# Gate stage of a decoder trunk: the last gate piece moved ahead of the square sums, the next head's first copies moved ahead of a store's wait, and two feature stores moved to SyncE

**Profiler page.** One profiled execution on the slowest core, in us unless ns is written; L12 is line 12 of the kernel. 1 busy time (PEld: TensorE's weight loads), 2 busy tenths in 40 slices (PEclk: granted clock), 3 DMA queues, 4 the chain that ended last, 5 costly groups with the idle time before them and its releaser, 6 DMA issues. The chain is left out here.

```text
span 3030.0 us, 46684 instructions
## 1 busy us (share of the span) xinstructions
PE 2789.8 (92%) x17082; PEld 2559.6 (84%) x17082; DVE 1292.4 (43%) x3010; ACT 836.5 (28%) x1559; POOL 413.6 (14%) x560
## 2 busy tenths in 40 slices
PE   6999998999997898878949999899999999999998
PEld 5888998988987666664638888699989999999998
DVE  7555412443443576324526666445343331233321
ACT  4221111012111344333526656422132220011110
POOL 2121000222221433227710000000000000000000
PEclk8999999999998899988969999999999999999999
DMA  3222223123232676568640112333211113211132
GB/s 130 89 82 68 67 87 127 70 97 109 82 112 64 205 209 200 151 172 229 197 102 26 50 50 73 128 116 144 94 50 42 48 49 110 91 42 42 42 106 87
DMA packets 194206, 305.99 MB, mean 101 GB/s; under 512 B 41423, under 2 KB 147086, under 8 KB 191942
## 3 DMA queue, kind: packets, MB, share of 16 engines
q1 hardware_dynamic: 155394, 221.13, 23.3%
q0 software_dynamic: 20400, 63.59, 6.0%
q10 hardware_dynamic: 18260, 19.36, 2.0%
HBM read 238.73 MB, written 78.24 MB: 105 GB/s over the span
## 5 line engine op out<-in xcount | busy, mean ns | idle before, releaser
L2636 PE MATMUL tr_ps<-tr_act_in_r,tr_w_hi 128*128 128x364 f32 (+1 forms) x2496 | 488.0, 331 | 0.0
L2636 PEld LDWEIGHTS tr_ps<-tr_act_in_r,tr_w_hi 128*128 128x128 f32 x2496 | 429.6, 190 | 0.0
L2636 PE MATMUL tr_ps<-tr_wide_r,tr_w_hi 128*128 128x364 f32 (+1 forms) x1632 | 315.8, 329 | 0.0
L2636 PE MATMUL tr_ps<-tr_act_in_r,tr_w_r 128*128 128x364 f32 (+1 forms) x1248 | 278.6, 332 | 14.0 <-DVE tr_act_in_r L2877 6.9
L2636 PEld LDWEIGHTS tr_ps<-tr_wide_r,tr_w_hi 128*128 128x128 f32 x1632 | 277.4, 188 | 0.0
L2636 PEld LDWEIGHTS tr_ps<-tr_act_in_r,tr_w_r 128*128 128x128 f32 x1248 | 219.7, 190 | 15.4 <-issue 15.4
L63 PE MATMUL hg_ps<-tokens_hi,gw_lo 128*128 128x364 f32 (+1 forms) x576 | 197.3, 343 | 21.3 <-ACT hg_g_stage L2267 8.8
L64 PE MATMUL hg_ps<-tokens_r,gw_hi 128*128 128x364 f32 (+1 forms) x576 | 193.0, 335 | 0.0
L65 PE MATMUL hg_ps<-tokens_hi,gw_hi 128*128 128x364 f32 (+1 forms) x576 | 192.9, 335 | 0.0
L2636 PE MATMUL tr_ps<-tr_wide_r,tr_w_r 128*128 128x364 f32 (+1 forms) x816 | 180.1, 329 | 3.3 <-DVE tr_wide_r L2832 3.3
L2728 ACT ACTIVATE tr_w_hi<-tr_w 128x1024 fp32r<-128x1024 f32 (+2 forms) x76 | 88.6, 1166 | 311.8 <-DMA tr_w<-w_down_in 184.7
(11 more groups left out here) (513 smaller groups left out, 5215.5 us busy)
## 6 DMA issues: line engine op xcount, KB each, us to landing
cc_pages<-cache_in SPq DMA_DIRECT2D x256, 128.0 KB, 3.1
tr_w<-w_gate_up_in SPq DMA_DIRECT2D x44, 512.0 KB, 3.4
sa_v_pages<-cache_in POOLq DMA_DIRECT2D x256, 64.0 KB, 2.6
proj_feat<-hg_g_stage POOLq DMA_DIRECT2D x24, 544.0 KB, 3.8
tr_act_in<-proj_feat SPq DMA_DIRECT2D x24, 544.0 KB, 5.2
gw<-w_gates_in SPq DMA_DIRECT2D x24, 512.0 KB, 4.0
sa_k_pages<-cache_in SPq DMA_DIRECT2D x192, 64.0 KB, 2.8
tr_w<-w_down_in SPq DMA_DIRECT2D x16, 704.0 KB, 4.0
```

Source lines behind the costliest of these rows:

```text
L2636: last = pe.matmul(ps[:, 3 * bs + c, 0:z - a], wp, xp[:, k, a:z], start=(k == 0 and n == 0), stop=(k == len(tiles) - 1 and n == 2))
```

**Starting point.**

| | us |
|---|---|
| median of 3 runs | 3038.42 |
| lowest and highest | 3037.74, 3042.3 |
| span of the profiled execution | 3030.0 |
| PE busy in it | 2789.8 (92%) |
| DVE, ACT, POOL busy | 1292.4, 836.5, 413.6 |
| mean granted TensorE clock | 0.953 |

**Task.**

```
(hq, hf, hi, hg, su, nq, ..., ga, gb, gc) = split(rms_norm(x) @ w_in)
...
log_f = logaddexp(log(max(lb, LB_FLOOR)), log1p(-lb) + log_sigmoid(hf))
k_in  = (1 - lb) * sigmoid(-hf)
o, s  = hgrn2_scan(silu(hq), log_f, k_in, hi, s0)          # 4 heads of 128
o_a   = rms_norm(o, hg_out_norm) * silu(hg)
...
m = sigmoid(ga) * (o_a @ wb[0]) + sigmoid(gb) * (o_b @ wb[1]) + sigmoid(gc) * (o_c @ wb[2])
```

**Change tried.** Six edits belong together. (1) In the project stage SP, not POOL, stores the last two feature chunks, and their completion is counted on a semaphore `last_feat` that outlives the stage; SP waits for it in the gate stage, ahead of the first `raw` loads. (2) SP loads two chunks of gate weights in the project stage, so chunk 1 is there when the gate stage begins. (3) PE computes piece 17 ahead of the square sums in all heads but the last. (4) ACT copies piece 17 right after the squares, ahead of the square root. (5) After the state stores, and ahead of the wait for the output, ACT does the next head's forget sigmoids and copies of pieces 0 and 1. (6) SP loads also the next head's chunk 1 at the end of a head, ahead of the next head's `raw` rows. The last head is written out behind the loop on PE and ACT.

```diff
-            sp.dma_start(gates.w[:, 0], first_gate).then_inc(gate_in, 16)
+            for s in range(2):
+                sp.dma_start(gates.w[:, s], w_gates[s]).then_inc(gate_in, 16)
...
             sp.wait_ge(S["h_stored"], 32)
+            for s in range(2):
+                sp.wait_ge(f_copied_a, NF + s + 1)
+                sp.wait_ge(f_copied_v, NF + s + 1)
+                sp.dma_start(feat_out[(NF - 2 + s) * P:(NF - 1 + s) * P, :], stage[:, s]).then_inc(gates.last_feat, 16)
...
-            with pool.Fori(0, NF // 2) as i:
+            with pool.Fori(0, NF // 2 - 1) as i:
...
-            act.wait_ge(gate_in, 16)
+            act.wait_ge(gate_in, 32)
...
-        gw_in, g_out = [new_sem("hg_gw_in0"), new_sem("hg_gw_in1")], [new_sem("hg_g_out0"), new_sem("hg_g_out1")]
+        gw_in, g_out = [new_sem("hg_gw_in0"), new_sem("hg_gw_in1", 16)], [new_sem("hg_g_out0"), new_sem("hg_g_out1")]
...
+            sp.wait_ge(gates.last_feat, 32)
...
-                for m in range(1, CHUNKS + more):
+                for m in range(2, CHUNKS + more):
                     load_gate_weights(h, m)
             with sp.Fori(0, NHG - 1) as h:
-                head(h, 1)
+                head(h, 2)
             ahead_weights.load(sp, *ahead_in)
             head(NHG - 1, 0)
...
+            def forget_gates(h):
+                act.wait_ge(S["raw_in"], h * 48 + 48)
                 act.wait_ge(S["sig_used"], h * 4 + 1)
                 act.activation(sig[:, 0], raw[:, 1], ACT.Sigmoid).then_inc(S["sig_done1"], 1)
                 act.activation(sig[:, 1], raw[:, 1], ACT.Sigmoid, scale=-1.0).then_inc(S["sig_done1"], 1)
+
+            def head(h, more):
...
-                copy_gates(h, 0, AT_START + LEVELS)
+                copy_gates(h, 2, AT_START + LEVELS)
...
+                if more:
+                    copy_gates(h, LAST, LAST + 1)
                 act.wait_ge(S["var_set"], h + 1)
                 act.activation(rstd[:], rstd[:], ACT.Sqrt).then_inc(S["root"], 1)
-                copy_gates(h, 3 * CHUNKS - 1, 3 * CHUNKS)
+                if not more:
+                    copy_gates(h, LAST, LAST + 1)
...
+                if more:
+                    forget_gates(h + 1)
+                    copy_gates(h + 1, 0, 2)
                 act.wait_ge(S["out_set"], h + 1)
                 act.dma_start(out_t[bass.ds(h * P, P), :], o[:]).then_inc(S["stored"], 16)
...
+                if more:
+                    gate_pieces(h, 3 * CHUNKS - 1, 3 * CHUNKS)
                 pe.wait_ge(S["sq_done"], h * 3 + 3)
                 pe.wait_ge(S["o_copied"], h + 2)
                 for n, (a, z) in enumerate(COLS):
                     last = pe.matmul(ps[:, (3, 4, 2)[n], 0:z - a], ones[:], rstd[:, a:z], start=True, stop=True)
                 last.then_inc(S["ssq_mm"], 1)
-                gate_pieces(h, 3 * CHUNKS - 1, 3 * CHUNKS)
+                if not more:
+                    gate_pieces(h, 3 * CHUNKS - 1, 3 * CHUNKS)
```

More of the change, by code:

```diff
@@ L68, with __init__ @@
 class GateWeights:
-    def __init__(self, nc, ctx):
+    def __init__(self, nc, ctx, new_sem):
+        self.last_feat = new_sem("last_feat")
         self.token_hi = ctx.enter_context(nc.sbuf_tensor("wt_hi", [P, 2, KD, TOK_CHUNK], R32))
@@ L97, in stage_semaphores, with project_stage @@
     nc.all_engine_barrier()
-def project_stage(nc, gates, first_gate, x_t, g_mix, x, x_lo, x_hi, w_feat, w_tok, feat_out, tok_out, a_re, a_im, log_dt, b_in, c_in, d_in, h0_in, ident_in, s5_rows, h_prompt, h_sample):
+def project_stage(nc, gates, w_gates, x_t, g_mix, x, x_lo, x_hi, w_feat, w_tok, feat_out, tok_out, a_re, a_im, log_dt, b_in, c_in, d_in, h0_in, ident_in, s5_rows, h_prompt, h_sample):
     NQ = 4
@@ L2267, in copy_gates @@
                     act.activation(g_stage[:, s, a:z], ps[:, 5 + c, 0:z - a], ACT.Copy).then_inc(g_copied, 1)
-            with act.Fori(0, NHG) as h:
-                act.wait_ge(S["raw_in"], (h + 1) * 48)
+            LAST = 3 * CHUNKS - 1
+            def forget_gates(h):
+                act.wait_ge(S["raw_in"], h * 48 + 48)
                 act.wait_ge(S["sig_used"], h * 4 + 1)
@@ L2285, in _ @@
                         act.activation(k_rows[0:SB * ST, NTL], ps[0:SB * ST, 2, 0:P], ACT.Copy).then_inc(S["rows_copied"], 1)
-                copy_gates(h, AT_START + LEVELS, 3 * CHUNKS - 1)
+                copy_gates(h, AT_START + LEVELS, LAST)
                 act.wait_ge(S["o_mm"], h + 2)
@@ L2295, in _ @@
                 act.dma_start(state_s[:, bass.ds(h, 1)].rearrange("b o d v -> (o d) b v"), s_new[:]).then_inc(S["state_stored"], 16)
+                if more:
+                    forget_gates(h + 1)
+                    copy_gates(h + 1, 0, 2)
                 act.wait_ge(S["out_set"], h + 1)
                 act.dma_start(out_t[bass.ds(h * P, P), :], o[:]).then_inc(S["stored"], 16)
+            forget_gates(0)
+            copy_gates(0, 0, 2)
+            with act.Fori(0, NHG - 1) as h:
+                head(h, True)
+            head(NHG - 1, False)
         @block.tensor
@@ L2311, in gate_pieces, with head @@
                     done.then_inc(g_mm, 1)
-            with pe.Fori(0, NHG) as h:
+            def head(h, more):
                 gate_pieces(h, 0, AT_START)
@@ L2367, in _ @@
                 last.then_inc(S["ssq_mm"], 1)
-                gate_pieces(h, 3 * CHUNKS - 1, 3 * CHUNKS)
+                if not more:
+                    gate_pieces(h, 3 * CHUNKS - 1, 3 * CHUNKS)
+            with pe.Fori(0, NHG - 1) as h:
+                head(h, True)
+            head(NHG - 1, False)
         @block.vector
@@ L2994, in build_program @@
             x_hi = ctx.enter_context(nc.sbuf_tensor("tokens_hi", [P, KD, T], R32))
-            gates = GateWeights(nc, ctx)
-            project_stage(nc, gates, i["w_gates"][0], i["x_t"], i["g_mix"], x, x_lo, x_hi, i["w_feat"], i["w_tok"], feat, tok, i["s5_a_re"], i["s5_a_im"], i["s5_log_dt"], i["s5_b"], i["s5_c"], i["s5_d"],
+            gates = GateWeights(nc, ctx, new_sem)
+            project_stage(nc, gates, i["w_gates"], i["x_t"], i["g_mix"], x, x_lo, x_hi, i["w_feat"], i["w_tok"], feat, tok, i["s5_a_re"], i["s5_a_im"], i["s5_log_dt"], i["s5_b"], i["s5_c"], i["s5_d"],
                           i["s5_h0"], i["ident"], s5_rows, o["s5_p"], o["s5_s"])
```

**Effect.** The kernel now needs 0.76% less time.

The changed kernel took 3016.53 us (median of 4 runs, 3007.34 to 3019.02) beside 3038.08 for the kernel before on the same chip (4 runs, 3035.19 to 3042.30): a ratio of 0.9924, 95% interval 0.9907 to 0.9941, so faster by 0.6 to 0.9%. The forecast was 3010.0 with the range 3004 to 3021. The time lies in the range, and the gain is 21.6 us by the medians where 28.5 were forecast. The profiled execution took 3015.71 us, of which its span is 3014.2.

The account below looks back on a forecast made before the run. PE, busy 92% of the span, was taken as the bound. Head 0's 10.5, two transitions of 8.0 and the third's 2.0 sum to 28.5 us: span 3001.5, plus 8.42 gives 3010 us, range 3004 to 3021.

Parts of the forecast that it names:

- late `raw`, a late split or an unshortened barrier: Rivals in the gate stage: raw rows or POOL's split late at transitions, or its start still waiting; 3015 to 3022, chance 0.21.
- The barrier: Gate stage's start: no wait for POOL's store to land; gain 2.7 to 3.2 us, 3.2 taken.
- The second chunk: Head 0: POOL splits weight chunk 1 during piece 0, removing 4.54 us idle and 2.81 of half clock; gain 7.35 us.
- The work of a transition, 25.9 us: PE between heads: six pieces and square sums at full clock, plus 1.7 half clock: 27.6 us, gain 8.0 each.
- `raw` at the first two transitions: All raw rows land 9.3 us after the first issue; ACT's copy 0 comes at t17 + 13.2, before piece 3 at 14.0.
- L: Time from chunk 7's weight issue to raw's landing at a transition; taken as 9.3 us, and 14.3 at the third.
- The slack of 0.8: At the first two transitions ACT's copy 0 was to be ready 0.8 us before PE starts piece 3.
- the rival called late `raw`: Late raw at two transitions: some 1.7 idle and 1.7 half clock each, 6.8 us less gain, 3017; shared chance 0.21.
- The third transition: Before the last head raw queues behind 2 MB; PE stands 2.5 to 4.2 us; gain 1.0 to 3.8, 2.0 taken.
- The split beside the reciprocal: POOL's weight split overlaps DVE's 6.95 us reciprocal at transitions with neither stopped; nothing added.
- Nothing: Longer written-out code, one more project-stage load and the last head were each put at no cost or gain.
- DVE as the bound: Rival: DVE sets the transitions, PE waits at line 2320, only head 0's gain is left: 3028; range 3022 to 3032, 0.04.

Follow-up runs that it names:

- `raw` alone: Changed kernel with v and state loads behind chunk 2 and ACT's state stores behind the first copies; L 10.86, 11.01 and 15.68 us, no total time given.
- the kernel with `raw` ahead: Changed kernel with SP issuing the next head's three raw rows behind chunk 6 of the weights instead of chunk 7; 3010.12 us, ratio to before 0.9904.
- `raw` ahead and the 2 MB late: Raw rows issued ahead of chunk 7, plus the next stage's 2 MB issued behind the last head's chunk 3; 3011.71 us, ratio to before 0.9910.

**Why the forecast was right, and where it was off.**

The direction, the places and the mechanism were right; the size was 7 us too large. The time lies in the range 3004 to 3021, but above the forecast's own sum with its bounds (3004 to 3016) and in the band that it kept for late `raw`, a late split or an unshortened barrier (3015 to 3022, a chance of 0.21). So the range held because this rival had been let in. Of the 7.5 us that the profiles lack, the transitions lack 6.2, nearly all by late `raw`; half clock in the first and the last head took 1.9 more.

- *The barrier.* Right in kind, 4.0 to 4.4 us instead of 3.2. The forecast let 2.80 us pass between the last arrival and the first instruction, as in the earlier trace rows; 2.12 passed from DVE's copy itself.
- *The second chunk.* Right: POOL splits it at 508.17 to 511.73, no wait is left. 5.6 to 6.5 us instead of 7.35. Together head 0 gave 10.9 for 10.5 forecast.
- *The work of a transition, 25.9 us.* Right: 0.97 idle, 2.0 for half clock (4.0 us of piece 17 at half speed) and 25.9 make 28.9 of the first one's 28.93. Half clock is at 1.7 to 2.0, near the 1.7 taken; it falls on piece 17, in the first head also on the o product ahead of it, and not on the sums.
- *`raw` at the first two transitions: the step that failed.* "All are there at 720.8, or 9.3 after the first issue" took a median over three loads for the last one. L is 10.8 to 11.4 us, that is 1.5 and 2.1 more. The misreading is 0.8 of it, since in the kernel before the last row landed 10.1 after the first issue, and ACT's waking 0.1; the other 0.6 and 1.2 are a later landing whose cause stays open. L is 10.9 to 11.0 with its neighbours gone, so what was newly put beside `raw` is not shown to be the cause. The slack of 0.8 turned into waits of 0.97 and 1.55. This is the rival called late `raw`, with half of its price: it forecast 1.7 idle and 1.7 half clock more each, and the half clock behind the wait did not come.
- *The third transition: the same term, mis-sized further.* L 17.0 for 14.3. The misreading is only 0.2 of it (14.5 in the kernel before) and ACT's state stores 1.0; with `raw` alone L is still 15.68, so most of the rest stays open. The wait is 7.27 instead of 2.5 to 4.2, with half clock on both sides of it, and the term came out at -1.2 for 2.0. The forecast also left POOL's split unpriced beside the 2 MB: it was done at 842.86 (the last row below), 2.4 us after PE was ready for piece 3 (840.44), so PE would have stood there with `raw` in time too, as the kernel with `raw` ahead shows (2.68).
- *The split beside the reciprocal.* Right: at the first transition POOL's 1.04 and 2.40 us lie inside the reciprocal's 6.95, all at their usual length. DVE's product behind it, with two inputs, took 2.18 instead of the 1.29 of the earlier trace rows, and it began 1.03 us before POOL's subtraction ended (626.99). The Trainium skill (SBUF — State Buffer, "SBUF: two separate sides") says that a DVE operation with two SBUF inputs and a GpSimd operation that reads SBUF shut each other out of the shared ports for a whole instruction; this row agrees with it, and the reciprocal, which has one input, was not shut out. At the second transition the product took 3.27, and both times it ended 1.15 us after POOL's subtraction (628.14 against 626.99, 735.00 against 733.85). PE waited for neither. The second transition's product and subtraction, then the third's subtraction:

```profile
731.73 3.27 DVE L2508 TENSOR_TENSOR hg_o<-hg_o,hg_rstd 128x1088 f32<-128x1088 f32 x1
...
731.45 2.40 POOL L2247 TENSOR_TENSOR gw_lo<-gw,gw_hi 128x1024 fp32r<-128x1024 f32 x1 [0.23 <-issue]
...
840.52 2.34 POOL L2247 TENSOR_TENSOR gw_lo<-gw,gw_hi 128x1024 fp32r<-128x1024 f32 x1 [0.23 <-issue]
```

- *Nothing.* Not quite: in the first head half clock set in 2.8 us ahead of the squares (605.63 against 608.44) and cost 1.0 in the o product, and the last head took 0.9 more, with no new wait. That this is half clock is read from the stretches, not tested.
- *DVE as the bound.* Refuted: the next head's first product never waits for DVE, in any of these kernels.

**What to carry to other kernels.**

A transfer's median landing over several loads in a row is not the landing of the last of them, and a consumer waits for the last: take it from the consumer's own wait, or look at each landing by itself. Here even that would have given 10.1 us, and the same loads then took 10.4 to 12.0, so a slack of 0.8 read from one place was none. Where work moves up, look at what its in-order queue takes along: here a 512 KB load tied to the moved piece pulled the next head's rows behind it, and loads that depend on nothing belong ahead of loads that do. When one late arrival is mended, ask for the second latest at once (`raw` and the split were both late beside the 2 MB, and only with `raw` ahead and the 2 MB late no wait was left).

**What the runs showed that was not expected.**

- SP's issue of a load is not a constant: about 0.34 us, but 9.38 for the second v load at the third transition (830.66), with the 2 MB and `raw` still under way, and 5.7 to 9.4 for the same load there in seven other profiles. What SP issues behind it waits as long: the state load came at 840.15.
- Spreading sixteen 8-column matmuls among 24 full gate matmuls doubled the half-clock stretch, from 6.8 to 13.6 us, in two of the four heads and shortened it in the other two.
- Executions with the same code differ in where and how often the clock falls: the changed kernel has 37.5 us of half clock between 498 us and its last piece in one profile and 44.4 in the other, and its third transition took 36.50 and 38.77.
